# Half of the next stage's matmuls placed between the prenorm transposes of a transformer layer

### What does this kernel compute?

```python
def reference(x, mem, ...):                     # one layer, B=8, S=2048, D=1024
    h = rmsnorm(x, g_mix_pre[l])
    proj = h @ w_in[l]                          # queries, keys, values, forget gates
    ...                                         # y_fox (causal), y_chk (banded)
    y = jnp.concatenate([rmsnorm(y_fox...), rmsnorm(y_chk...)], axis=-1)
    x = x + rmsnorm(y @ w_out[l], g_mix_post[l])
    h = rmsnorm(x, g_mem_pre[l])
    mem_n = rmsnorm(mem, g_mem_kv[l])
    y = memory_cross_attention(h, mem_n, w_mq[l], w_mk[l], w_mv[l], w_mo[l])
    x = x + rmsnorm(y, g_mem_post[l])
    h = rmsnorm(x, g_ff_pre[l])
    y = jnp.square(jax.nn.relu(h @ w_ff1[l])) @ w_ff2[l]   # 1024 -> 4096 -> 1024
    x = x + rmsnorm(y, g_ff_post[l])
    return x
```

### What does the change do?

`out_proj_phase` takes two functions. `after_proj` is called behind the projection and issues a weight load of the next stage; `filler` is called behind the transposes of tiles 0 and 1 and ahead of those of tiles 2 and 3. The filler of the first use is the query projection for tokens 0 to 255; the one of the second use is the first MLP matmul, with ReLU and square, for tokens 0 to 255 and the first two of eight weight slices. The other 256 tokens of these parts follow behind the transposes, in matmuls of 256 columns where there were 512. The order of the weight loads stays.

```diff
@@ -462,7 +462,7 @@
...
-    def out_proj_phase(srcT, B_srcT, wsl2, g_post, g_pre, dstT, B_dstT):
+    def out_proj_phase(srcT, B_srcT, wsl2, g_post, g_pre, dstT, B_dstT, filler=None, after_proj=None):
         pre = {}
         for t in range(4):
             bks = []
@@ -474,10 +474,17 @@
             postnorm_residual(bks[0], bks[1], g_post, t)
             if t == 2:
                 pre[0] = prenorm_pre(xres[:, 0, :], [B_xres[0]])
-        for t in range(4):
-            if t not in pre:
-                pre[t] = prenorm_pre(xres[:, t, :], [B_xres[t]])
-            prenorm_tr(pre[t][0], pre[t][1], g_pre, dstT, B_dstT[t], t * 128)
+        if after_proj is not None:
+            after_proj()
+        prenorm_tr(pre[0][0], pre[0][1], g_pre, dstT, B_dstT[0], 0)
+        pre[1] = prenorm_pre(xres[:, 1, :], [B_xres[1]])
+        prenorm_tr(pre[1][0], pre[1][1], g_pre, dstT, B_dstT[1], 128)
+        pre[2] = prenorm_pre(xres[:, 2, :], [B_xres[2]])
+        pre[3] = prenorm_pre(xres[:, 3, :], [B_xres[3]])
+        if filler is not None:
+            filler()
+        prenorm_tr(pre[2][0], pre[2][1], g_pre, dstT, B_dstT[2], 256)
+        prenorm_tr(pre[3][0], pre[3][1], g_pre, dstT, B_dstT[3], 384)
 
     next_hT = p1_prenorm(0)
     memT, B_memT = actT.next()
@@ -763,7 +770,19 @@
 
         wo = [load_w(wview(w_out_d)[:, :, h * 512:(h + 1) * 512]) for h in range(2)]
         h2T, B_h2T = actT.next()
-        out_proj_phase(yT, B_yT, wo, "mix_post", "mem_pre", h2T, B_h2T)
+        wq = [load_w(wview(w_mq_d)[:, :, 0:512])]
+        qT, B_qT = actT.next()
+
+        def q_half(hf, h2T=h2T, B_h2T=B_h2T, qT=qT, B_qT=B_qT, wq=wq):
+            c0, c1 = hf * 256, hf * 256 + 256
+            for dc in range(8):
+                wt, wb = wq[dc // 4]
+                bk, bb = rotAll.next()
+                mm_group(bk[:, 0:256], [(wt[:, k, (dc % 4) * 128:(dc % 4) * 128 + 128], h2T[:, k, c0:c1]) for k in range(8)],
+                         reads=[wb] + B_h2T[2 * hf:2 * hf + 2], writes=[bb])
+                evac(qT[:, dc, c0:c1], bk[:, 0:256], [bb], B_qT[2 * hf:2 * hf + 2], scale=1.0 / 16)
+        out_proj_phase(yT, B_yT, wo, "mix_post", "mem_pre", h2T, B_h2T, filler=(lambda: q_half(0)),
+                       after_proj=(lambda: wq.append(load_w(wview(w_mq_d)[:, :, 512:1024]))))
 
...
@@ -771,14 +790,7 @@
...
-        wq = [load_w(wview(w_mq_d)[:, :, h * 512:(h + 1) * 512]) for h in range(2)]
-        qT, B_qT = actT.next()
-        for dc in range(8):
-            wt, wb = wq[dc // 4]
-            bk, bb = rotAll.next()
-            mm_group(bk[:, :], [(wt[:, k, (dc % 4) * 128:(dc % 4) * 128 + 128], h2T[:, k, :]) for k in range(8)],
-                     reads=[wb] + B_h2T, writes=[bb])
-            evac(qT[:, dc, :], bk[:, :], [bb], B_qT, scale=1.0 / 16)
+        q_half(1)
         oT, B_oT = actT.next()
         def mem_S(hd):
             Ps = []
@@ -816,24 +828,40 @@
         mem_PV(3, prevP)
         wmo = [load_w(wview(w_mo_d)[:, :, h * 512:(h + 1) * 512]) for h in range(2)]
         h3T, B_h3T = actT.next()
-        out_proj_phase(oT, B_oT, wmo, "mem_post", "ff_pre", h3T, B_h3T)
+        U = Rot([bank[0], bank[1]])
+        NSPLIT = 2
+        wff1 = {0: load_w(wview(w_ff1_d)[:, :, 0:512])}
+
+        def ffn1_unit(g, cc, c0, c1, h3T=h3T, B_h3T=B_h3T, wff1=wff1, U=U):
+            wt, wb = wff1[g]
+            ffc = 4 * g + cc
+            bk, bb = U.next()
+            mm_group(bk[:, c0:c1], [(wt[:, k, cc * 128:(cc + 1) * 128], h3T[:, k, c0:c1]) for k in range(8)],
+                     reads=[wb] + B_h3T[c0 // 128:c1 // 128], writes=[bb])
+            rl, rlb = f32p.next()
+            S.add("act", (lambda e, rl=rl, bk=bk: e.activation(out=rl[:, c0:c1], in_=bk[:, c0:c1], func=AF.Relu)), reads=[bb], writes=[rlb])
+            S.add("dve", (lambda e, rl=rl, ffc=ffc: e.tensor_tensor(out=arena[:, ffc, c0:c1], in0=rl[:, c0:c1], in1=rl[:, c0:c1], op=ALU.mult)),
+                  reads=[rlb], writes=[B_ar[ffc]])
+
+        def ffn1_filler():
+            for g in range(NSPLIT):
+                for cc in range(4):
+                    ffn1_unit(g, cc, 0, 256)
+        out_proj_phase(oT, B_oT, wmo, "mem_post", "ff_pre", h3T, B_h3T, filler=ffn1_filler,
+                       after_proj=(lambda: wff1.__setitem__(1, load_w(wview(w_ff1_d)[:, :, 512:1024]))))
 
...
-        U = Rot([bank[0], bank[1]])
         for g in range(8):
-            wt, wb = load_w(wview(w_ff1_d)[:, :, g * 512:(g + 1) * 512])
-            for cc in range(4):
-                ffc = 4 * g + cc
-                bk, bb = U.next()
-                mm_group(bk[:, :], [(wt[:, k, cc * 128:(cc + 1) * 128], h3T[:, k, :]) for k in range(8)],
-                         reads=[wb] + B_h3T, writes=[bb])
-                rl, rlb = f32p.next()
-                S.add("act", (lambda e, rl=rl, bk=bk: e.activation(out=rl[:], in_=bk[:, :], func=AF.Relu)), reads=[bb], writes=[rlb])
-                S.add("dve", (lambda e, rl=rl, ffc=ffc: e.tensor_tensor(out=arena[:, ffc, :], in0=rl[:], in1=rl[:], op=ALU.mult)),
-                      reads=[rlb], writes=[B_ar[ffc]])
+            if g < NSPLIT:
+                for cc in range(4):
+                    ffn1_unit(g, cc, 256, 512)
+            else:
+                wff1[g] = load_w(wview(w_ff1_d)[:, :, g * 512:(g + 1) * 512])
+                for cc in range(4):
+                    ffn1_unit(g, cc, 0, 512)
             if g == 2 and I + 1 < NSB and stage > 7:
                 next_hT = p1_prenorm(I + 1)
         if stage == 70:
```

### Where does the old version spend its time?

How to read it: one execution, slowest core, us unless ns; L and a number is a source line. 1 busy time by engine, 2 the same in 40 slices (tenths; PEclk the granted TensorE clock), 3 DMA queues, 4 the chain that set the end, 5 groups by cost and what they waited for, 6 DMA issues and landing times.

```text
span 1735.5 us, 19283 instructions; the slowest of 8 cores (1726.4 to 1735.5 us)
## 1 busy us (share of the span) xinstructions
PE 1254.0 (72%) x5552; PEld 552.3 (32%) x5552; DVE 573.7 (33%) x1147; ACT 760.2 (44%) x1571; POOL 103.2 (6%) x122
## 2 busy tenths in 40 slices
PE   1377457689697666669878755776978886566996
PEld 1233123334242223334333222333434222233442
DVE  2124444330422443432132244343223213344312
ACT  3015744430228755442116875444111698545311
POOL 1010000001010000001100000000110000000110
PEclk9688679789898668879979976777997987588998
DMA  9676034759981006359966001536996600045795
GB/s 155 168 111 100 1 73 65 114 88 156 176 133 22 1 25 97 49 97 148 160 149 101 1 1 38 84 50 107 155 158 144 91 1 1 1 62 85 100 153 112
DMA packets 138469, 153.27 MB, mean 88 GB/s; under 512 B 10240, under 2 KB 131328, under 8 KB 138240
## 3 DMA queue, kind: packets, MB, share of 16 engines
q0 software_dynamic: 121824, 121.79, 49.0%
q1 hardware_dynamic: 16544, 30.25, 5.4%
HBM read 265.42 MB, written 9.51 MB: 158 GB/s over the span
## 4 chain that ended last, share of the span: by engine, by line
PE 53%; ACT 19%; DVE 11%; issue 10%; DMA 4%; SPq 1%; ACTq 1%; DVEq 0%; POOLq 0%
PE pb L410 46%; ACT pt L649 5%; ACT pt L665 3%; PE tpf L410 3%; DVE f32p L435 3%; PE pm L410 3%; DMA y<-x 2%; DVE actT L398 2%; ACT f32p L717 2%; PE tpf L393 2%; ACT f32p L719 1%; ACT xn L366 1%; DVE actT L741 1%; DMA rb<-rel_bias 1%; ACT pt L366 1%
## 5 line engine op out<-in xcount | busy, mean ns | idle before, releaser
L410 PE MATMUL pb<-actT,wsl 128*128 128x512 bf16 (+1 forms) x1856 | 443.7, 405 | 44.9 <-ACT kmT L420 28.6
L410 PEld LDWEIGHTS pb<-actT,wsl 128*128 128x128 bf16 x1856 | 193.5, 105 | 288.6 <-issue 102.5
L410 PE MATMUL pb<-wsl,actT 128*128 128x512 bf16 x800 | 187.5, 397 | 29.3 <-DVE actT L741 20.4
L410 PE MATMUL pb<-wsl,arena 128*128 128x512 bf16 x768 | 171.0, 379 | 0.0
L393 PE MATMUL tpf<-cbf,xn 128*128 128x128 bf16 x400 | 48.5, 297 | 167.2 <-ACT xn L385 99.6
L834 ACT ACTIVATE f32p<-pb 128x512 f32<-128x512 f32 x128 | 76.4, 597 | 184.5 <-PE pb L410 179.7
L649 ACT ACTIVATE pt<-pb,biasI 128x512 bf16<-128x512 f32 (+2 forms) x240 | 137.5, 656 | 21.7 <-PE pb L410 12.2
L835 DVE TENSOR_TENSOR arena<-f32p 128x512 bf16<-128x512 f32 x128 | 88.6, 692 | 157.9 <-ACT f32p L834 157.9
L410 PEld LDWEIGHTS pb<-wsl,actT 128*128 128x128 bf16 x800 | 80.5, 101 | 136.2 <-issue 50.9
L410 PE MATMUL pb<-pt,fv 128*128 128x512 bf16 (+1 forms) x240 | 89.1, 374 | 30.9 <-ACT pt L649 14.8
L410 PEld LDWEIGHTS pb<-wsl,arena 128*128 128x128 bf16 x768 | 75.2, 98 | 90.6
(11 more groups left out here) (123 smaller groups left out, 1337.8 us busy)
## 6 DMA issues: line engine op xcount, KB each, us to landing
wsl<-w_ff POOLq DMA_DIRECT2D x64, 1024.0 KB, 11.0
wsl<-w_in POOLq DMA_DIRECT2D x24, 1024.0 KB, 11.4
y<-x SPq DMA_DIRECT2D x16, 512.0 KB, 7.1
xres<-x SPq DMA_DIRECT2D x16, 512.0 KB, 5.7
wsl<-w_out POOLq DMA_DIRECT2D x8, 1024.0 KB, 11.1
wsl<-w_mq POOLq DMA_DIRECT2D x8, 1024.0 KB, 9.7
wsl<-w_mo POOLq DMA_DIRECT2D x8, 1024.0 KB, 11.6
out<-xres SPq DMA_DIRECT2D x16, 512.0 KB, 6.0
```

The costliest lines, as they stand in the source:

```text
L410: inst = e.matmul(out_ap, lhsT=l, rhs=r, start=(first and i == 0), stop=(last and i == n - 1))
```

### How long did it take before?

| what | value |
|---|---|
| time, median of 2 runs | 1737.86 us (1736.71 to 1739.01) |
| the profiled execution's own time | 1737.24 us |
| span of the slowest core | 1735.5 us |
| TensorE busy | 1254.0 us, 72% |
| ScalarE busy | 760.2 us, 44% |
| VectorE busy | 573.7 us, 33% |
| transposes (L393): busy, idle ahead of them | 48.5 us, 167.2 us (61.6 us of it until VectorE's copy, L398) |
| chain that ended last | TensorE 53%, ScalarE 19%, VectorE 11%, issue 10%, DMA 4% |
| granted TensorE clock of the cores | 0.829 to 0.841 of full speed |

### What happened to the run time?

Run time stayed within half a per cent, up by 0.3%.

The changed kernel took 1746.99 us (median of 25 runs), the kernel before 1742.0 us in the same set (24 runs). The ratio is 1.003, with a 95% interval of 1.0017 to 1.0042: slower by about 5 us. In some executions, the profiled one of the moved square among them, four cores ran at a lower granted clock and took longer; the ratios leave such executions out (without them the medians are 1745.5 and 1740.1 us), and of that profile only cores 0 to 3 are read.

A forecast was written before the change was run, and what follows sets the result against it. It took TensorE's wait for the next stage's normalised activations as the bound. Gains of 0.4 to 1.1 us over eight phases, about 6 us at best, half taken back for the clock, gave 1735 us, 1727 to 1743.

The forecast's parts named there:

- the serial pair of transposes is moved, not hidden: Next stage's token tiles: third and fourth transposes still follow the filler half, same bank and two copies, nothing beside them; small gain.
- The transposes did run faster: Third and fourth transposes: may run at full clock, 0.6 us instead of 1.01, about 0.8 us for the pair.
- the wait ahead of the memory attention: Last evacuation before the memory attention, now half as wide, cuts some 0.3 us of its 1.12 us wait.
- the clock may fall again in some phases: New gap between a phase's halves: clock may fall again in some phases, costing up to 1.7 us each.
- took back half of the gain: Over eight phases: half of the about 6 us gain at best was removed for possible clock falls.
- the new gap lasts about 4.3 us: Pause between the halves: about 4.3 us with 1.2 us of transposes in it; clock had halved in a fifth microsecond.
- the last VectorE square delay the third copy by 0.4 us: In front of the MLP: the last VectorE square delays the third copy by perhaps 0.4 us.
- a weight load comes late in the last block: Strongest way to end slower: this in the last block, plus clock falls in all eight phases, 1745 us.
- Weight loads keep their order: Weight loads of the split phases: order unchanged; no size given.
- the gain of the query part: Query projection, forecast like every phase: 0.4 to 1.1 us gained per phase, over eight phases, before the clock's cost.

### Why was the prediction wrong?

The prediction was 1735 us, with 1727 to 1743, that is a gain of 3 us; measured were 1747.0 us beside 1742.0 us for the kernel before, a loss of 0.3%. About 4 us of the distance to the forecast is the level: the kernel before took 1742.0 us in this set and 1737.86 us in the two runs known then. The rest, about 8 us, is the change itself: 5 us lost where 3 were to be gained.

**The main cause.** The MLP part of the change loses 7.7 us on the mean of the cores (3.1 in the first three blocks, 4.6 in the last), the query side wins 4.2. Two things make up the loss. TensorE's clock falls a second time in the pause between the halves of the MLP matmul, 1.65 us in each block (96 matmuls in 15.79 us instead of 14.14). And in the last block the fourth weight slice comes up to 4.9 us late, on four of eight cores by 1.2 us or more; behind the three longest of these waits the clock fell once more, so that the slice cost one core 6.7 us and the mean of the cores 2.8. Together this is over 9 us a core; the rest of the MLP part won some 1.5 back. With spare matmuls in the pause and that slice loaded early, the kernel took 1732.4 us, 0.36% less than the kernel before; with the spare matmuls alone it took 1736.6 us, with the early load alone 1737.2 us, and with only the query part split 1736.5 us, beside 1739.4 us before.

**Right: the serial pair of transposes is moved, not hidden.** Behind the first half TensorE still waits for two transposes and two VectorE copies, 4.28 us in the query part; before it was 4.98 us. The transposes did run faster, 0.61 us instead of 1.01, as forecast from the clock, and the wait ahead of the memory attention fell from 1.12 to 0.86 us where 0.3 us less was forecast.

**Right in kind, wrong in weight: the clock.** The prediction said that the clock may fall again in some phases, for up to 1.7 us each, and took back half of the gain. The price was right (1.65 us), the count was not: it fell in 31 of 32 MLP parts and in 4 of 32 query parts, about 7 us a core where 3 had been taken back. The step that failed is "the new gap lasts about 4.3 us". The prediction itself had the last VectorE square delay the third copy by 0.4 us, but it booked that as 0.4 us of time and did not add it to the pause. The MLP's pause was 4.76 us. With the square moved behind the copy it was 4.28 us, and the clock stayed in 11 of the 12 parts that were read in the first three blocks; with the query's pause stretched to 5.30 us the clock fell there too, and 64 matmuls took 8.81 us instead of 7.15. The length is not all: in the last block the clock fell behind the 4.28 us too, on all four cores that were read, and the four query parts that lost it did so behind 4.28 to 4.31 us. So the longer pause is shown as the cause for the first three blocks; what decides at 4.28 us stays open. The Trainium skill, TensorE: Matmul & The Clock Gate, section "HAM oscillation — how this bites in real kernels", says that a wait between two bursts can throttle TensorE again, so that each next burst starts cold. These traces agree, at 1.65 us a burst, and here two sets of transposes stood in the pause and no idle stretch of it was over 1.95 us.

**Named, but only as the tail: a weight load comes late in the last block.** "Weight loads keep their order" is true, but not their times. Splitting a matmul by columns keeps the first slice's buffer until both halves are done. The load behind it was issued 3.3 us later on the core with the longest wait, 10.2 us ahead of its use where it had been 13.1, and took about 15 us. The prediction put nothing into its sum for this. With that slice in another buffer no core waited, and the part of the last block from the second transposes ahead of the MLP to its last matmul fell from 124.65 to 121.87 us.

**Mis-sized: the gain of the query part.** The forecast was 0.4 to 1.1 us per phase. The query parts themselves, from the second transposes to the memory attention, went from 97.29 to 96.67 us in four blocks, 0.16 us each. The clock ate it: the first matmuls behind the transposes run at half clock, and they did so longer than before. Granted clock (the number behind the brackets) at the start of the query projection in the last block, before:

```profile
1547.00:1548.00 1.00, 1.00 (x4) 0.50 0.00 0
1548.00:1549.00 1.00, 1.00 (x4) 0.59 0.00 0
1549.00:1550.00 1.00, 1.00 (x7) 1.00 0.00 0
```

and after:

```profile
1541.00:1542.00 1.00, 0.63 (x4) 0.50 1.23 157
...
1545.00:1546.00 1.00, 1.00 (x7) 0.61 0.47 76
1546.00:1547.00 1.00, 1.00 (x11) 1.00 0.00 0
```

Before, matmuls started at 1546.07 and the clock rose at about 1548.8, 2.7 us later; after, they started at 1541.37 and it rose at about 1545.8, 4.4 us later. That is 1.7 us more at half speed, 0.85 us lost. Over all 32 query parts the rise came 3.6 us after the first matmul before and 4.4 us after, 0.4 us lost in each, and the four second falls come to another 0.2 us each on the mean. The burst of the last block started 4.7 us earlier and the full clock came 3.0 us earlier.

**Not foreseen: the output projection.** Most of the query side's 4.2 us, 3.1 us, came in the output projection behind the memory attention (68.66 to 65.59 us in four blocks). Nearly all of it is the clock: before, the 64 matmuls started at half clock in all eight cases of the last block (15.66 us) and in 6 of 24 earlier ones, and after the change in none (13.97 us), which is 2.8 us a core. In the last block the stage went from 18.34 to 16.38 us. Its wait ahead of the first matmul is not the reason by its length alone: in the last block it shrank from 2.55 to 2.29 us (core 3), but the half clock had also stood behind waits of 2.10 us before, and after the change the clock stayed full behind 2.35 us. Why the clock stayed was not found.

### What carries over to other kernels?

Filler work placed ahead of a serial chain on the same in-order engine doesn't hide the chain, and there is little to win; work between the links, where the engine waits, could hide it (spare matmuls fitted there without making the pause longer, real work was not tried). Add every delay of the engines beside it to the new pause before you price the clock: half a microsecond on VectorE decided between a full and a halved clock in three of four blocks, and one moved instruction decided it back there, spare matmuls in all four. When a weight tile is used in two passes, its buffer is free one pass later; look up the next load's issue, landing and use before you call the loads unchanged.

### What did the runs show of the hardware?

- The clock's answer to a pause changed within a microsecond, but not at one length. With 1.2 us of transposes inside it, 4.76 us between two bursts brought the clock down in 23 of 24 MLP parts of the first three blocks, and 5.30 us in all 24 query parts of the second to fourth. Behind 4.28 us it depended on the place: of the query parts of the changed kernel and of the four kernels with only the query part split, with spare matmuls, with the early load and with both, the clock fell in 28 of 40 in the first block and, where the pause was 4.28 to 4.32 us, in none of 110 in the later ones. With 2.2 us of spare matmuls inside, 4.76 us left it at full in 32 of 32.
- Idle waits without any work, for the late slice in the last block: the clock fell behind all eight of 3.48 to 4.90 us, behind 2.89 us but not behind 3.04 us, and behind none of 1.20 to 1.88 us. In some of them it fell only after the work had begun again, by up to 1.3 us.
- At the query projection the clock rose 2.7 to 6.0 us after the first matmul in the kernel before and 3.4 to 4.9 us after it in the changed one. The start of a burst and the rise of the clock are not tied to each other by a fixed time.
- The same 1 MB slice, loaded by all eight cores in the same stretch of the last block, took 8.1 to 14.8 us to land in the changed kernel and 8.6 to 11.6 us before; on core 3, which waited longest, five loads in a row took 14.6 to 17.8 us (10.2 to 13.8 before). That the two loads 3.5 us apart, where there had been 6.9, are the reason was not tried.
